# Odd weight tiles moved from SyncE's DMA queue to a GpSimd queue

## The diff under test

From tile 18 on, tiles with an odd number are issued by GpSimd instead of SyncE. GpSimd's issue has the same wait for the slot, and signals on semaphores of its own, one for each slot. TensorE waits on the semaphore of whichever engine issued the tile. The five stores of new cache rows, which GpSimd issued as soon as the rows were ready, are now issued at the place of tile `END["heads"]` in GpSimd's stream, behind the attention.

```diff
@@
+        slot_full_pool = [sem(f"slot_full_pool{s}") for s in range(SLOTS)]
@@
+        by_pool = lambda n: n >= 2 * SLOTS and n % 2 == 1
@@ def _(sp):
             for n, (src, dims) in enumerate(stream):
+                if by_pool(n):
+                    continue
                 if n == HEAD:
                     sp.wait_ge(page_full[0], 64)
                 if n >= SLOTS:
@@ def _(pool):
             pool.dma_start(o["hist"], t["hist"][NT:HIST, :]).then_inc(s["caches_stored"], 16)
-            pool.wait_ge(s["u_ready"], 1)
-            pool.dma_start(o["u"], ext[0:T, :]).then_inc(s["caches_stored"], 16)
-            pool.wait_ge(s["lat_ready"], 1)
-            pool.dma_start(o["lat_p"], lattok[0:NO, 0, 0:KVL]).then_inc(s["caches_stored"], 16)
-            pool.dma_start(o["kr_p"], lattok[0:NO, 0, KVL:CW]).then_inc(s["caches_stored"], 16)
-            pool.dma_start(o["lat_s"], latnew[:, 0:KVL]).then_inc(s["caches_stored"], 16)
-            pool.dma_start(o["kr_s"], latnew[:, KVL:CW]).then_inc(s["caches_stored"], 16)
+            for n, (src, dims) in enumerate(stream):
+                if n == END["heads"]:
+                    pool.wait_ge(s["u_ready"], 1)
+                    pool.wait_ge(s["lat_ready"], 1)
+                    pool.dma_start(o["u"], ext[0:T, :]).then_inc(s["caches_stored"], 16)
+                    pool.dma_start(o["lat_p"], lattok[0:NO, 0, 0:KVL]).then_inc(s["caches_stored"], 16)
+                    pool.dma_start(o["kr_p"], lattok[0:NO, 0, KVL:CW]).then_inc(s["caches_stored"], 16)
+                    pool.dma_start(o["lat_s"], latnew[:, 0:KVL]).then_inc(s["caches_stored"], 16)
+                    pool.dma_start(o["kr_s"], latnew[:, KVL:CW]).then_inc(s["caches_stored"], 16)
+                if by_pool(n):
+                    pool.wait_ge(s["tile_used"], n - SLOTS + 1)
+                    pool.dma_start(ring[n % SLOTS][:, 0:int(np.prod(dims))], src).then_inc(slot_full_pool[n % SLOTS], 16)
@@ def take(*dims):
                 n = tile[0]
-                pe.wait_ge(slot_full[n % SLOTS], 16 * (n // SLOTS + 1))
+                nth = sum(1 for i in range(n % SLOTS, n + 1, SLOTS) if by_pool(i) == by_pool(n))
+                pe.wait_ge((slot_full_pool if by_pool(n) else slot_full)[n % SLOTS], 16 * nth)
```

## The computation

```python
mod = jax.nn.silu(c) @ w_mod + b_mod                  # 2048 x 12288
h = rms_norm(x, norm1) * (1.0 + sc1) + sh1
z = h @ w_in                                          # q latent | kv latent | rotary key | pooling input
q = rms_norm(rope(rms_norm(c_q, q_a_norm) @ w_q_b), q_gain)
o = concat([attention(q, latent cache), pool_mix(u)])
x = x + g1 * (o @ w_out)
h = rms_norm(x, norm2) * (1.0 + sc2) + sh2
y = x + g2 * ((jax.nn.silu(h @ w_gate) * (h @ w_up)) @ w_down)    # d_ff 5632
```

## Where the time went without the edit

| | |
|---|---|
| measured time, median of 3 | 864.64 us (863.74 to 867.05) |
| span of the profiled execution, slowest core | 867.9 us |
| spans of the 8 cores | 856.7 to 867.9 us |
| TensorE busy | 639.4 us (74%) |
| VectorE, ScalarE, GpSimd busy | 80.7, 75.4, 26.8 us |
| DMA traffic | 283.90 MB, mean 327 GB/s |
| chain that ended last | DMA 73%, TensorE 25% |
| stream tile, median from issue to landing | 24.9 us (w_mod) to 26.4 us (w_down) |

### One profiled run, no edit

How to read it: one execution, slowest core, us unless ns; L and a number is a source line. 1 busy time by engine, 2 the same in 40 slices (tenths; PEclk the granted TensorE clock), 3 DMA queues, 4 the chain that set the end, 5 groups by cost and what they waited for, 6 DMA issues and landing times.

```text
span 867.9 us, 6747 instructions; the slowest of 8 cores (856.7 to 867.9 us)
## 1 busy us (share of the span) xinstructions
PE 639.4 (74%) x2971; PEld 211.1 (24%) x2971; DVE 80.7 (9%) x159; ACT 75.4 (9%) x145; POOL 26.8 (3%) x44
## 2 busy tenths in 40 slices
PE   1569998879988796899977666666666666655666
PEld 0124332323353242427213111111111122111111
DVE  0001311221020402100012000000000000000001
ACT  0013221310021210200001000000000000000000
POOL 4600000000010000000000000000000000000000
PEclk9968998999987979567998999999999999999999
DMA  8999899999999999998999999999999999999996
GB/s 263 273 330 312 268 338 338 341 332 335 330 337 330 333 339 338 338 335 303 314 343 342 344 325 340 341 341 338 338 332 348 336 341 335 343 336 330 336 341 228
DMA packets 40843, 283.90 MB, mean 327 GB/s; under 512 B 5179, under 2 KB 5372, under 8 KB 8816
## 3 DMA queue, kind: packets, MB, share of 16 engines
q1 hardware_dynamic: 38544, 276.46, 94.9%
q0 software_dynamic: 1600, 4.67, 1.8%
q10 hardware_dynamic: 672, 2.36, 0.9%
HBM read 282.98 MB, written 0.53 MB: 327 GB/s over the span
## 4 chain that ended last, share of the span: by engine, by line
DMA 73%; PE 25%; issue 1%; POOL 0%; ACT 0%; DVE 0%; SPq 0%; DVEq 0%; POOLq 0%
DMA ring<-in_w_mod 22%; DMA ring<-in_w_down 17%; DMA ring<-in_w_up 15%; DMA ring<-in_w_gate 12%; PE pair L750 4%; PE pair L831 3%; PE pair L1008 3%; PE pair L833 2%; DMA ring<-in_w_out 2%; DMA ring<-in_w_q_b 2%; PE pair L1054 2%; PE pair L792 2%; PE pair L812 1%; PE pair L980 1%; DMA lane<-in_lane 1%; DMA cachetok<-in_cache,idx 1%
## 5 line engine op out<-in xcount | busy, mean ns | idle before, releaser
L1054 PE MATMUL pair<-ring,h2T 128*36 128x512 f32 (+2 forms) x768 | 167.9, 564 | 94.2 <-DMA ring<-in_w_up 55.5
L750 PE MATMUL pair<-ring,cs 128*32 128x512 f32 x768 | 116.2, 712 | 57.2 <-DMA ring<-in_w_mod 47.6
L1008 PE MATMUL pair<-ring,aT 128*36 128x512 f32 (+1 forms) x336 | 81.8, 609 | 47.8 <-DMA ring<-in_w_down 47.7
L1054 PEld LDWEIGHTS pair<-ring,h2T 128*36 128x36 f32 (+1 forms) x768 | 40.3, 114 | 218.7 <-DMA ring<-in_w_up 90.9
L792 PE MATMUL pair<-wk,latT 128*128 128x512 f32 x128 | 64.2, 648 | 0.5 <-ACT krT L352 0.5
L750 PEld LDWEIGHTS pair<-ring,cs 128*32 128x32 f32 x768 | 21.3, 120 | 132.1 <-DMA ring<-in_w_mod 81.0
L1008 PEld LDWEIGHTS pair<-ring,aT 128*36 128x36 f32 (+1 forms) x336 | 16.8, 114 | 111.7 <-DMA ring<-in_w_down 84.8
L509 DVE TENSOR_REDUCE rk<-sqk 128x8 f32<-128x1024 f32 (+1 forms) x19 | 23.1, 1218 | 140.6 <-ACT sqk L358 140.6
L792 PEld LDWEIGHTS pair<-wk,latT 128*128 128x128 f32 x128 | 25.9, 214 | 28.9 <-issue 27.8
L1008 PE MATMUL pair<-ring,mixT 128*36 128x512 f32 (+1 forms) x128 | 28.9, 596 | 3.6 <-DMA ring<-in_w_out 3.6
L831 PE MATMUL pair<-ring,xT 128*51 128x512 f32 (+1 forms) x128 | 30.8, 562 | 0.0
(11 more groups left out here) (238 smaller groups left out, 333.4 us busy)
## 6 DMA issues: line engine op xcount, KB each, us to landing
ring<-in_w_mod SPq DMA_DIRECT2D x96, 1024.0 KB, 24.9
ring<-in_w_gate SPq DMA_DIRECT2D x44, 1024.0 KB, 25.7
ring<-in_w_up SPq DMA_DIRECT2D x44, 1024.0 KB, 26.1
ring<-in_w_down SPq DMA_DIRECT2D x42, 1024.0 KB, 26.4
ring<-in_w_out SPq DMA_DIRECT2D x16, 1024.0 KB, 17.5
ring<-in_w_in SPq DMA_DIRECT2D x16, 928.0 KB, 22.7
ring<-in_w_q_b SPq DMA_DIRECT2D x3, 1024.0 KB, 19.7
xT<-in_xT ACTq DMA_DIRECT2D x2, 1040.0 KB, 20.8
```

What stands on the lines that cost most here:

```text
L750: ins = pe.matmul(B[6 + i % 2][32 * j:32 * j + 32, :], cs[:, k, :], w[:, j * BLK:(j + 1) * BLK], start=(k == 0), stop=(k == KD - 1), tile_ ...
L1008: ins = pe.matmul(pair[1][h * HALF_AT:h * HALF_AT + M, a, :], lhsT, w[:, j * BLK:(j + 1) * BLK], start=first, stop=last)
L1054: ins = pe.matmul(out, rows_of(h2T[:, k, :], k == 0), w[:, i, h * w_:(h + 1) * w_], start=(k == 0), stop=(k == KD - 1))
```

## Timing with the edit

The edit cost 0.98% of the run time.

Medians of six runs each: the changed kernel takes 874.42 us (869.46 to 880.24) beside 864.85 us before (861.3 to 867.05). The ratio is 1.0098, with an interval of 1.0059 to 1.0136.

A forecast was written before the change was run, and what follows sets the result against it. The prediction took the DMA engines' rate of moving the weight stream as the bound. No gain in rate and 0 to 2 us for tiles landing together gave 864.6 + 1 us, predicted as 865.5 us, range 852 to 880 us.

The forecast's parts named there:

- likeliest case: Whole kernel: time within 0.5% of the kernel before, chance 0.47, with 865.5 us predicted.
- The kernel is bound by the rate of the DMA engines wherever the change acts: Whole weight stream: engines busy throughout 600 to 800 us at 337 GB/s, TensorE busy for 124.87 of 200 us.
- Two queues give no gain in rate: Stream from tile 18 on: moving 124 tiles, about 130 MB, to another queue brings no gain over 337 GB/s.
- Tiles that share the engines may land together: Stretches from 84 and 400 us and the end: two tiles in flight land together, wasting part of a slot, 0 to 2 us.
- the sum of 864.6 + 1 us: Whole kernel: 864.6 us, plus 1 us for tiles landing together, put at 0 to 2 us.
- the chance of slower: Whole kernel: slower than before by over 0.5%, chance 0.28.
- The strongest way to slower: GpSimd's queue: poorer at 299 GB/s against 336, adding 48 us for 130 MB, 913 us; little expected; slower overall 0.28.
- The later stores lie on no path: Stores of new cache rows, now behind the attention: small and on no path, so no time added.

## Looking back

### Why the prediction was right in its range and wrong in its likeliest case

**The outcome and its main cause.** The changed kernel was 1.0% slower (874.42 us to 864.85, ratio 1.0098, 1.0059 to 1.0136), and 0.5% slower on another chip (869.16 us to 864.61, ratio 1.0047, 1.0015 to 1.0078). The main cause is that two DMA queues with tiles of the same stream run through the 16 DMA engines at once. That is shown for the 0.4 to 0.5%; the other half of the 1.0%, seen in one set of runs alone, is not. Neither GpSimd's queue nor consuming in pairs accounts for it alone. With all tiles from 18 on in GpSimd's one queue the kernel took 864.55 us (ratio 1.0008), and with SyncE's one queue and TensorE made to wait for tiles two by two 865.36 us (ratio 1.0015), neither resolved from no change. With two queues only behind the attention it took 867.39 us, ratio 1.0039 (1.0012 to 1.0065), in the mean 3.6 us more than with GpSimd's one queue (1.6 to 5.5) and 2.1 us more than with one queue and pairs (0.4 to 3.9). With the last 13 tiles of that given back to SyncE it was still 1.0040 (1.0009 to 1.0071). The interval for pairs alone reaches 1.0042, so a share of the cost can be theirs.

**Its parts.** First, the rate: on two chips, in the 380 us from 440 to 820 us, the kernels with one queue moved 129.3 to 129.5 MB for each core and those with two 128.7 to 128.9, at an engine share of 1.00 in both. That is 1.5 to 1.9 us. It is measured and its inside isn't: why the engines move less is open. The first pair of traces doesn't show it (128.4 MB before, 128.9 after). Second, the end: behind the last wait for a tile TensorE had 4 matmuls left before (1.08 us) and 32 after (8.8 us) on the slowest core, and the DMA engines idled for 10.8 us behind 820 us instead of 8.1; in the mean of the eight cores for 9.0 instead of 6.8, on the other chip for 9.6 instead of 6.6. Giving the last 13 tiles back to SyncE took this away (6.4 us), but no gain in time was resolved from it: with two queues behind the attention alone the ratio was 1.0040 without the longer end and 1.0039, on the first chip, with it. Third, not in every execution, the `w_in` projection: on two cores of the first trace, at a granted clock of 0.81, TensorE was busy for 59.73 of 60 us, freed slots too slowly, and the DMA engines idled for 10% of the time, 6.0 us. On the slowest core that is the largest part of the difference of 9.1 us. That it comes from the change isn't shown. Stretches at 0.81 from 90 to 180 us are in this trace and in all four traces of one chip, two of them of kernels with one queue throughout, and in none of four traces of another chip, the changed kernel's among them. Of these five traces the two with two queues ahead of `w_in` had idle DMA engines in it, and the three with one queue there had none, which is too few to decide. On the chip without them `w_in` lost nothing, and the whole loss was half as large. With the end put right, two queues behind the attention still cost 0.40%, about 3.5 us, and the rate covers some half of that. The rest stays open.

**The kernel is bound by the rate of the DMA engines wherever the change acts.** This held for the long stages (share 1.00 from 600 to 800 us before and after), and failed for `w_in` on the two cores at a clock of 0.81. Before, the engines were at share 1.00 there too, but TensorE was busy for 57.63 of 60 us at a clock of 0.94. The two limits lay within a few per cent of each other, and the prediction weighed only one.

**Two queues give no gain in rate.** Right. The prediction had read 327 and 317 GB/s of engine time from 30 to 60 us with three queues active, beside 337 for one queue, and took it for no gain. Those rows leaned towards a loss, and a small one was measured, 0.4 to 0.5%. The Trainium skill, "DMA: Bandwidth & Descriptors", section "Issuing engines are not separate DMA queues", says that DMAs of all issuing engines run on the same 16 DMA engines and interleave, and that several issuers save only issue time. The traces agree that there is no gain in rate; the small loss isn't in that section.

**Tiles that share the engines may land together, which wastes part of a slot: 0 to 2 us, at the two stretches where TensorE held the slots (from 84 and from 400 us) and at the end.** This is the step that failed, by its size: it is the only term of the sum of 864.6 + 1 us, and the medians moved by 9.6 us and, on the other chip, by 4.6 us. The mechanism is in the trace. TensorE's longest waits at `w_gate` and `w_up` grew from 1.9 to 3.4 us and are on GpSimd's tiles alone, which took 26.7 us from issue to landing on the slowest core, beside 23.3 us for SyncE's. The end by itself took 2.2 to 3.0 us more of idle DMA engines in the mean of the cores. At the two stretches no cost of two queues is seen: from 84 to 105 us the mean DMA share went from 0.86 to 0.96 on the other chip, and from 0.94 to 0.76 in the first pair of traces, but a kernel with one queue there had 0.76 too; from 400 to 410 us it lay between 0.53 and 1.00 on the cores of the kernel before, and between 0.62 and 0.99 after. Two terms were missing, the rate (1.5 to 1.9 us) and, where it occurs, `w_in` at a lower clock (6.0 us). That 874.42 us lies in the range of 852 to 880 us is due to its width, since the terms of the sum reach 866.6 us at most; the chance of slower had been put at 0.28.

**The strongest way to slower is that GpSimd's queue is the poorer one (299 GB/s, 913 us).** Not so. With nearly the whole stream in it, 262.11 MB, it ran at 340.3 GB/s from 440 to 820 us, as SyncE's does. So the 299 GB/s does not hold for large tiles; that it came from small packets, as the prediction suspected, fits and was not tested by itself. Slower was right as a rival, by another way.

**The later stores lie on no path.** Borne out. The kernel with all tiles in GpSimd's queue keeps them, at a ratio of 1.0008.

**What the clock explains.** Pairs lower it. From 600 to 800 us it was 0.96 to 1.00 on 36 of 40 cores fed one by one, by either queue (five traces), and 0.88 to 0.96 on all 40 cores fed in pairs, by two queues or by the added wait (five traces). The four others fed one by one had 0.81, so pairs aren't the only thing that lowers it. None of this cost time there: even on those four cores TensorE was busy for at most 152.5 of 200 us, and the DMA share was 1.00. Whether pairs also bring on the 0.81 in `w_in` isn't shown. Cores with it, from 200 to 240 us, were two of eight in the first trace of the changed kernel and four of eight in that with two queues up to the attention, and none in eight other traces, one of them the changed kernel's again.

### What to carry to other kernels

This stream, which keeps the DMA engines at share 1.00, had nothing to gain from a second issuer, and lost 0.4 to 1.0%: less rate, tiles that become usable two at a time, and a longer end. Where a second queue is needed all the same, letting the last 13 tiles go through one queue left 4 matmuls behind the last wait instead of 32 on most cores, though no gain in time was resolved from it. And look for stages where the consumer is nearly as busy as the engines: in `w_in` a granted clock of 0.81 instead of 0.94 turned a DMA bound into a TensorE bound, and an average over the whole kernel doesn't show it.

### What the runs showed of the hardware

- TensorE has a granted clock of 0.81 over stretches of 90 us and more, in every trace of four kernels on one chip, those with one queue among them, always on both cores of a neighbouring pair (such as 2 and 3, or 6 and 7). The changed kernel's first trace has it on core 3 from 90 to 180 us, with the DMA share near 1 (below), and on cores 0 and 1 into `w_in`. The Trainium skill, "TensorE: Matmul & The Clock Gate", section "Seeing it yourself", tells of a peak-current limit that takes a die to 13/16 of the clock once three of its cores run dense matmuls. The level agrees with the 0.81; that it covered pairs of cores and not always the die differs from it (from 90 to 120 us of the same trace 0.81 on cores 2 and 3, 1.00 on cores 0 and 1).

```profile
90.00:180.00 90.00, 90.00 (x395) 31.47 (x394) 17.62 (x31) 22.54 (x45) 8.98 (x17) 0.81 0.99 336
```

- A share of 1.00 isn't a fixed rate: with the engines busy throughout, 338.0 to 340.8 GB/s were moved for each core by one queue and 338.6 to 339.2 by two. On each of two chips by itself one queue moved more, by 0.4 and 0.5%.
- GpSimd's issue of a 1 MB tile took 0.53 us, 65 of them 34.29 us of 200, and lay on no path.
